# All four attention score steps in one group ahead of the value projections, in all eight PSUM banks

## The edit

The list has S 2 and S 3 directly behind S 1. Step i writes banks 2i and 2i+1. VectorE takes S 0 and S 1 out at once, with their maxima, and S 2 and S 3 with theirs in the step of the first value projection's second half. ScalarE's exponentials of the first eight heads move from S 2 to that same step. TensorE's waits follow the banks.

```diff
-         ("S", 0), ("S", 1), ("V", 0, 0, 2), ("V", 0, 2, 4), ("S", 2), ("S", 3), ("V", 1, 0, 2), ("V", 1, 2, 4),
+         ("S", 0), ("S", 1), ("S", 2), ("S", 3), ("V", 0, 0, 2), ("V", 0, 2, 4), ("V", 1, 0, 2), ("V", 1, 2, 4),
...
         def score_bank(i):
-            return 6 if i % 2 == 0 else 4
+            return 2 * i
...
-                if step == ("S", 2):
+                if step == ("V", 0, 2, 4):
                     softmax_exp(0)
...
+            def score_out(i):
+                dve.wait_ge(s_pe, i + 1)
+                for r in range(2):
+                    for e in range(2):
+                        t = 2 * (2 * i + e) + r
+                        ins = v.scalar_tensor_tensor(prob[:, t], negdist, SLOPES[t] * HD ** 0.5,
+                                                     ps[:, score_bank(i) + r, e * 2 * P:(e + 1) * 2 * P],
+                                                     ALU.mult, ALU.add)
+                ins.then_inc(s_left, 1)
...
                 for m in lo_pieces(step):
                     low(m)
+                if step == ("V", 0, 2, 4):
+                    score_out(2)
+                    score_out(3)
+                    softmax_max(1)
...
-                elif name == "S":
-                    (the same take-out, inline)
+                elif name == "S" and i < 2:
+                    score_out(i)
                     if i == 1:
                         softmax_max(0)
-                    if i == 3:
-                        softmax_max(1)
...
                     def states(m, q):
                         if i == 1 and q == 0:
                             pe.wait_ge(state_done, 2)
-                        if i == 0:
-                            pe.wait_ge(g_lo, KB)
+                        if i == 0 and q == 0:
+                            pe.wait_ge(s_left, 2)
...
                         if q == 0:
                             pe.wait_ge(left[n % 2], n // 2)
+                            pe.wait_ge(s_left, i + 1)
...
                 elif name == "S":
                     if i == 0:
+                        pe.wait_ge(swat_lo, 2)
+                        taken(pe, ("GB", 0))
+                        taken(pe, ("GB", 1))
+                    elif i == 1:
+                        pe.wait_ge(g_lo, KB)
+                    elif i == 3:
                         pe.wait_ge(kend_lo, GLA_HEADS)
-                        pe.wait_ge(swat_lo, 2)
                         pe.wait_ge(masked_done, GLA_HEADS)
-                    elif i >= 2:
-                        pe.wait_ge(s_left, i - 1)
```

## The computation

```python
hn = rmsnorm(h, norm_mix)
proj = hn @ w_in            # gq | gk | gv | gg | ga | sq | sk | sv | gate_a | gate_b
# sliding window
scores = einsum(qg, k_band) * HD ** -0.5 - slopes * dist
m = maximum(max(scores), sink)
p = exp(scores - m)
probs = p / (sum(p) + exp(sink - m))
o = einsum(probs, v_band)
# gated linear attention: per chunk of 64, with the state carried along
o_gla = (masked(q_dec @ k_dec)) @ v + q_dec @ state      # state = decayed sum of k_to_end^T v
merged = sigmoid(gate_a) * (y_gla @ w_bg) + sigmoid(gate_b) * (y_swa @ w_bs)
h = h + merged @ w_out
h = h + square(relu(rmsnorm(h) @ w_up)) @ w_down
```

## Baseline

| quantity | before |
|---|---|
| time, median of 3 runs | 337.89 us (337.52 to 367.93) |
| profiled execution: its own time, its span | 337.33 us, 335.5 us |
| PE (TensorE) busy | 331.0 us, 99% of the span |
| DVE (VectorE) busy | 276.6 us, 82% |
| ACT (ScalarE) busy | 246.8 us, 74% |
| granted TensorE clock, cores | 0.999 to 1.000 of full |
| chain that ended last, by engine | PE 90%, DVE 6%, DMA 2%, issue 1% |
| HBM | 247 GB/s over the span |

### Profiler output for the unedited kernel

One profiled execution on the slowest core, in us unless ns is written; L12 is line 12 of the kernel. 1 busy time (PEld: TensorE's weight loads), 2 busy tenths in 40 slices (PEclk: granted clock), 3 DMA queues, 4 the chain that ended last, 5 costly groups with the idle time before them and its releaser, 6 DMA issues.

```text
span 335.5 us, 4378 instructions; the slowest of 8 cores (335.0 to 335.5 us)
## 1 busy us (share of the span) xinstructions
PE 331.0 (99%) x1604; PEld 272.7 (81%) x1604; DVE 276.6 (82%) x325; ACT 246.8 (74%) x331; POOL 1.0 (0%) x7
## 2 busy tenths in 40 slices
PE   8999999999999999999999999999999999999996
PEld 7788788887888888889888866887788888888885
DVE  2889979888995574567949977989999998898894
ACT  4989579957865454623969989786899888788880
POOL 0000000000000000000000000000000000000000
PEclk9999999999999999999999999999999999999999
DMA  6998713352999746759599999999999999999501
GB/s 213 308 303 252 219 33 127 125 157 80 280 308 281 232 167 173 229 171 282 215 250 300 345 317 337 328 337 333 321 326 339 336 310 347 317 348 326 185 2 63
DMA packets 23781, 83.21 MB, mean 248 GB/s; under 512 B 2768, under 2 KB 3152, under 8 KB 23760
## 3 DMA queue, kind: packets, MB, share of 16 engines
q1 hardware_dynamic: 22896, 81.47, 75.4%
q10 hardware_dynamic: 864, 1.46, 1.4%
HBM read 82.40 MB, written 0.52 MB: 247 GB/s over the span
## 4 chain that ended last, share of the span: by engine, by line
PE 90%; DVE 6%; DMA 2%; issue 1%; ACT 0%; SPq 0%; DVEq 0%
PE ps L1042 26%; PE ps L1044 26%; PE ps L1043 26%; PE ps L1103 3%; DVE w_lo L764 2%; PE ps L1072 2%; DMA wa_raw<-wga 2%; PE ps L1302 1%; PE ps L1292 1%; PE ps L1325 1%; PE ps L1187 1%; DVE t_e L848 1%; PE ps L1144 1%; PE ps L1274 1%; PE ps L1272 1%
## 5 line engine op out<-in xcount | busy, mean ns | idle before, releaser
L525 ACT ACTIVATE w_hi<-w_raw 128x1024 fp32r<-128x1024 f32 (+1 forms) x62 | 63.7, 1044 | 15.3 <-PE ps L1044 13.9
L764 DVE TENSOR_TENSOR w_lo<-w_raw,w_hi 128x1024 fp32r<-128x1024 f32 (+1 forms) x62 | 72.1, 1205 | 2.9 <-ACT w_hi L525 2.9
L525 ACT ACTIVATE w_hi<-w_more 128x1024 fp32r<-128x1024 f32 x42 | 43.9, 1058 | 8.0 <-PE ps L1044 7.8
L764 DVE TENSOR_TENSOR w_lo<-w_more,w_hi 128x1024 fp32r<-128x1024 f32 x42 | 49.4, 1216 | 0.2 <-ACT w_hi L525 0.2
L764 DVE TENSOR_TENSOR w_lo<-w_gt,w_hi 128x1024 fp32r<-128x1024 f32 x32 | 38.0, 1216 | 1.3 <-ACT w_hi L525 1.1
L1042 PE MATMUL ps<-w_hi,xo_hi 128*128 128x512 f32 x96 | 38.5, 401 | 0.0
L525 ACT ACTIVATE w_hi<-w_gt 128x1024 fp32r<-128x1024 f32 x32 | 33.4, 1060 | 5.9 <-PE ps L1044 5.8
L1044 PE MATMUL ps<-w_hi,xo_lo 128*128 128x512 f32 x96 | 37.4, 390 | 0.0
L1043 PE MATMUL ps<-w_lo,xo_hi 128*128 128x512 f32 x96 | 37.4, 390 | 0.0
L1042 PE MATMUL ps<-w_hi,act_h_hi 128*128 128x512 f32 x64 | 25.9, 404 | 0.0
L1042 PE MATMUL ps<-w_hi,act_u_hi 128*128 128x512 f32 (+1 forms) x68 | 25.8, 380 | 0.0
(11 more groups left out here) (224 smaller groups left out, 698.6 us busy)
## 6 DMA issues: line engine op xcount, KB each, us to landing
w_raw<-wt SPq DMA_DIRECT2D x56, 512.0 KB, 7.4
w_more<-wt SPq DMA_DIRECT2D x42, 512.0 KB, 16.8
w_gt<-wt SPq DMA_DIRECT2D x32, 512.0 KB, 15.7
w_gates<-wt SPq DMA_DIRECT2D x9, 512.0 KB, 4.7
w_raw<-xt SPq DMA_DIRECT2D x6, 512.0 KB, 8.4
w_raw<-xh SPq DMA_DIRECT2D x6, 448.0 KB, 5.7
w_gates<-xh SPq DMA_DIRECT2D x2, 448.0 KB, 7.8
w_raw<-wt SPq DMA_DIRECT2D x2, 256.0 KB, 7.6
```

What stands on the lines that cost most here:

```text
L525: a.activation(w_hi[:, m % SLOTS, 0:size], raw_piece(n, size), ACT.Copy).then_inc(hi_done, 1)
L764: v.tensor_tensor(w_lo[:, s, 0:size], raw_piece(w_at(m), size), w_hi[:, s, 0:size].bitcast(F32), ALU.subtract).then_inc(lo_done, 1)
```

## A guess before measuring

TensorE, 99% busy, was taken as the bound. Two added waits less one saved visit, 0.8 + 0.25 - 0.4, gave about 0.6 us slower on 337.7 us: 338.3 us, between 337.2 and 339.5, within 2% at 0.97.

## On the chip

The edit cost 1.4% of the run time.

| quantity | before | after |
|---|---|---|
| time, median of 8 runs each | 337.85 us | 342.46 us |
| ratio after to before, 95% interval | | 1.0143 [1.0125, 1.0161] |
| profiled execution: its own time, its span | 337.33, 335.5 us | 343.58, 341.8 us |
| spans of the cores | 335.0 to 335.5 us | 338.7 to 341.8 us |
| mean granted TensorE clock, cores | 0.999 to 1.000 | 0.995 (four cores), 0.999 to 1.000 (four) |

The change makes the kernel slower: 1.43% by the ratio, 4.6 us by the medians; 0.6 us was forecast. The ratio leaves disturbed executions out.

A forecast was written before the change was run, and what follows sets the result against it.

The forecast's parts named there:

- What bounds the kernel: Whole kernel: TensorE is the bound, busy 99% of the span, so only work added to or taken from its sequence counts.
- The saving of about 0.4 us from one visit fewer to the half-height matmuls: Second score visit on TensorE: merging removes entering and leaving, 0.3 us plus perhaps 0.1 us at the next matmul.
- The wait of score step 1 for banks 2 and 3: TensorE at score step 1: idle about 0.8 us until VectorE has evicted the last history product from those banks.
- The wait for the first value states: TensorE at the second value projection's state matmuls: idle some 0.25 us until ScalarE has emptied banks 2 and 3.
- ScalarE's exponentials fall in idle time: ScalarE, with VectorE's take-out of the last two steps: four weight pieces ahead of TensorE, no wait for weight halves expected.
- VectorE's late take-out of score steps 2 and 3: VectorE, last two score steps: falls in idle time, four weight pieces ahead of TensorE, no wait for weight halves expected.
- The way to the other side: TensorE leaves both waits without loss because other work refills its queue; only the switch is saved, 337.3 us; no separate chance.

## Review

### Why the prediction of 0.6 us was wrong, and where 4.6 us went

**What bounds the kernel: right, but for the clock.** TensorE was taken as the bound, 99% busy with no gap at the scores, so that only what is added to its own sequence or taken from it counts. Of the 4.6 us lost, 3.3 us are gaps in its sequence, less what the merged visit saved; the rest is its clock, which the forecast left out.

**The saving of about 0.4 us from one visit fewer to the half-height matmuls: right.** It was read from the time that the second visit took beyond its matmuls. In the new order the next projection follows the last value matmul after 0.11 us, the steady spacing. With every other new wait but 0.2 us taken away, the stretch from the first score matmul to the first product with the state was 38.2 to 38.3 us against 38.4 to 38.5 us in the old kernel, so the saving is about 0.4 us. "Mode switching requires drain", says the Trainium skill's page TensorEngine Tiling (Array Packing), under Key Properties. The trace agrees, as far as it shows slower spacings at both edges of a run: on the way in 0.32 us for 0.23 and 0.22 for 0.12, on the way out 0.23 for 0.12 and 0.34 for 0.23, 0.4 us in all. In the old kernel, core 2:

```profile
145.62 0.39 PE L1044 MATMUL ps<-kend,w_lo 128*128 128x512 f32 x1
145.94 0.40 PE L1042 MATMUL ps<-kT_hi,qT_hi 64*128 64x256 f32 x2
146.16 0.29 PE L1043 MATMUL ps<-kT_lo,qT_hi 64*128 64x256 f32 x2
...
147.34 0.30 PE L1044 MATMUL ps<-kT_hi,qT_lo 64*128 64x256 f32 x2
147.57 0.50 PE L1042 MATMUL ps<-w_hi,xo_hi 128*128 128x512 f32 x1
147.91 0.40 PE L1043 MATMUL ps<-w_lo,xo_hi 128*128 128x512 f32 x1
```

**The wait of score step 1 for banks 2 and 3, forecast at 0.8 us: right.** The spacing there was 0.94 us for 0.12, so 0.8 us, and the restart added 0.1 us that was not counted. With the exponentials one step later, the stretch from the first score matmul to the first product with the state was 39.4 us; with step 1 run last as well, it was 38.6 us.

**The wait for the first value states, forecast at 0.25 us: ten times too small.** It cost 2.56 us and 0.10 us of restart. The failed step is the sentence that ScalarE's exponentials fall in idle time. They were placed ahead of the eviction of the value and state banks in ScalarE's order. The rounding of a weight piece stands ahead of them and can't start until TensorE has finished the third of the value projection's four weight pieces. So on core 1 the exponentials began at 161.10 us, 1.4 us before the last value matmul, took 4.1 us, and the evictions ended at 166.53 us; TensorE's next state matmul came at 166.58 us. The forecast had seen idle time on ScalarE but not worked out at what time the block would start and whether it would end before the eviction was due. With the exponentials one step later and nothing else changed, the wait shrank to 0.3 us and the restart, as forecast for it, and the kernel took 339.15 us, 1.0008 [0.998, 1.0035] times the old one on the same chip.

**The clock: not in the forecast at all.** After the 2.4 us of idle time the granted clock fell to 0.50, the 1.2 GHz level, on four of the eight cores in the profiled execution (44 of 72 over nine executions were at or below a mean of 0.995), which costs such a core 1.3 to 1.5 us. The slowest core, which sets the time, was one of them in all nine. With eleven idle-filling matmuls in the wait, and ScalarE just as late, all eight cores held 0.999 to 1.000 in the profiled execution (79 of 80 over ten), the stretch was the 41.7 us of an undisturbed core, and the kernel took 341.59 us, ratio 1.0076 [1.0049, 1.0103], against 1.0143 [1.0125, 1.0161] with the wait idle. The Trainium skill's page TensorE: Matmul & The Clock Gate, under What's actually happening, has the gate set by how busy the array has been. The trace agrees: same lateness of the states, no idle time, no fall.

**The sum as it came out.** The main cause is the place of the exponentials on ScalarE. On a core with full clock: 0.9 us (score step 1) + 2.7 us (states) - 0.4 us (one visit fewer) = 3.2 us, where the stretch shows 3.3 us. Add 1.3 to 1.5 us of clock on the slowest core: 4.5 to 4.8 us, where 4.6 us was measured. Without the exponentials in the way, 0.9 + 0.4 - 0.4 = 0.9 us would be left, close to the forecast.

**VectorE's late take-out of score steps 2 and 3: harmless, as forecast.** No wait for weight halves or for these banks appears on TensorE between 140 and 190 us.

**The way to the other side, that TensorE would leave the two waits without loss: it did not happen.** Both stand in the trace as idle time, 0.65 and 2.40 us.

What stays open: the scores began at 145.4 to 145.9 us on the cores of the old kernel's profile and at 145.4 to 147.4 us after. The latest start was on the slowest core, so this one execution shows 6.3 us between the spans and not 4.6 us. The listed waits there are for the first inputs, which the change doesn't touch, and late starts came without the long wait too (147.4 us on one core with the exponentials one step later). Their cause was not found. Nor is it known why the clock fell on some cores and not on others that waited as long.

### What to carry to other kernels

When a block of work is moved on an engine that is mostly idle, work out its start from what stands ahead of it in that engine's order, and its end against the next thing another engine waits for; an idle share says nothing about either. Put the eviction that frees a bank ahead of work that nobody waits for yet. On a kernel bound by TensorE, count the clock with a wait: here one of 2.4 us cost half as much again through it on about six cores in ten, and the slowest of the eight paid it in all nine executions.

### What the runs showed of the hardware

- One idle stretch of 2.4 us on TensorE, in an otherwise full stream, was enough to bring the clock from 1.00 to 0.50 on four of eight cores, and left it untouched on the others in the same execution. By the mean clock it was 44 of 72 cores over nine executions. On core 1 it fell about 1.2 us after the matmuls had begun again (166.58 us; the first slower spacing is at 167.87 us).
- With the exponentials one step later, idle stretches of 0.6 to 0.7 us (score step 1) and about 0.3 us were left, and none of 72 cores over nine executions had a mean clock below 0.999. The old kernel, whose profile has no wait there, had 6 of 264 cores at 0.994 or 0.995, so such a mean can come from elsewhere too.
- Restarting after a wait cost 0.10 us at the next spacing: 0.22 us for 0.12 behind a wait of 0.65 us and behind one of 2.40 us alike.
